# First two weight units in halves between parts of x, and four more units whose low half VectorE shares

## The chip, the cores and the metric

One program runs on the 8 cores of one Trainium2 chip. Each core takes 256 of the 2048 tokens and all weights; the cores exchange nothing. The metric is the device time of the slowest core, in microseconds (us). On a core, five engines work through instruction lists of their own, each in its written order, and wait for one another by semaphores: TensorE (PE), VectorE (DVE), ScalarE (ACT), GpSimd (POOL) and SyncE (SP), which here issues every DMA.

## The reference

One layer of a decoder trunk, in float32, with `d = 1024`:

```python
h = rms_norm(x, g1); z = h @ w_in                  # 17 blocks of 128 columns
zp, za, zg, zb, zc, zx = split(z)                  # 2, 3, 3, 3, 3, 3 blocks
ya = pool_mixer(zp, maps) * scale                  # running means over 2, 4, 8, 16 tokens
yb = silu(layer_norm(dwconv31(za * sigmoid(zg))))
yc = zb * dwconv3(zc * zx)
x = x + rms_norm(concat(ya, yb, yc) @ w_out)
x = x + rms_norm(cross_attention(rms_norm(x), rms_norm(mem)))   # 256 mem tokens, 4 heads
x = x + rms_norm(conv_ffn(rms_norm(x)))            # 2 x 2816 columns, 3 taps
```

## The kernel before

Activations lie with features on partitions; a core holds 288 token columns (256 and a halo of 32). Every product is made of three: each float32 operand is split into a rounded high half and the low half that remains, and TensorE adds high x high, high x low and low x high (`products`, L1219 to L1221). A **weight unit** is 128x1024 numbers, 512 KB: for the projections, one block of 128 output columns with its eight slices of 128 rows, so 24 matmuls. Units go in a fixed order: 0 to 16 are the blocks of `w_in` (gate and value of the three convolution chunks in turn, units 0 to 5; the pooling chunks, 6 and 7; then C, X and B of the three short convolutions, 8 to 16), 17 to 24 those of the keys, and so on.

A unit goes through four engines. SP loads it into one of seven `raw` slots (L382). ScalarE makes its high half (`weights_hi`, L448) in one of five `pair` slots, so unit u waits until the matmuls of unit u - 5 are done; it does so three units ahead of TensorE (`following`). GpSimd makes the low half (L415) by subtracting the high half from `raw`, and between the units adds the squares of mem (L424) and makes low halves of mem (L434). TensorE waits for the low half (`split_ready`). Of units 0 and 1, VectorE makes the second half of the low half (L816), GpSimd the first.

A result takes one of six PSUM banks in turn, and TensorE opens a bank only once its last user has released it: a pooling chunk's bank by `pooled_lo`, that of a short convolution's B by `sconv_lo` (both L807), others by a read of VectorE.

VectorE's list in the mixer: the low halves of x (L809), x's squares added up (L829), `rsqrt`, then `gated_values` for three chunks, `pool_chunk` for two (starting with L887, ending with L917), `pooled_lo(1)`, three `sconv_chunk` (starting with L863), and the keys. Into all of it are laid the 3 x 31 taps of the long convolution (`taps`, mostly L855), one or a few at a time where a wait would stand. ScalarE's list for block n of `w_in`: the high half of unit n + 3, squares and gains of mem, at n = 1, 4, 6 a gate's sigmoid (L525), at n = 10 and 12 the high half of a pooling result (L454, waiting for the end of its `pool_chunk`), and from n = 5 on a high half of mem.

At the start SP issues unit 0, x in two parts, and, after waits for these, the others; unit 5 stands behind mem and maps. The column sum of x's squares (`sum_x`) comes behind unit 1 on TensorE.

Of the kernel before, what the change touches and what calls it, by code (L numbers as in the profile page):

```python
# [24 lines left out]
F32 = mybir.dt.float32  # L25
F32R = mybir.dt.float32r
ALU = mybir.AluOpType
# [10 lines left out]
RAWS = 7  # L38
# [41 lines left out]
X_HALF = X_GAINS + KD // 2 * W  # L80
# [22 lines left out]
SUM_X_AT = 2  # L103
SUM_ATT_AT = 6
SHARED = 2
# [3 lines left out]
GATE_AT, MAPS_AT, POOLED_AT, SCONV_AT = (1, 4, 6), 10, (10, 12), 15  # L109
# [56 lines left out]
def build(nc, x, mem, par, maps, post, w_in, wk, wv, wq, wo, w_out, w_up, w_down, out):  # L166
    with ExitStack() as ctx:
# [105 lines left out]
        x_in = [sem(f"x_in{i}") for i in range(2)]  # L273
# [93 lines left out]
        def _(sp):  # L367
            def load(u):
                if u >= RAWS:
                    sp.wait_ge(lo_done, u - RAWS + 1)  # L370
                    if u - RAWS < SHARED:
                        sp.wait_ge(shared_lo, u - RAWS + 1)
# [23 lines left out]
            for u in range(5, len(UNITS)):  # L396
# [43 lines left out]
        def _(sc):  # L440
# [39 lines left out]
            for k in range(KD):  # L480
# [4 lines left out]
                if k == 2:  # L485
                    weights_hi(2)

            def mem_square(k):
# [5 lines left out]
                nc.scalar.activation(squares[:, k % 4, 0:M], mem_raw[:, k, :], ACT.Square).then_inc(mem_squared, 1)  # L494
                sc.wait_ge(mem_squared, k + 1)
# [979 lines left out]
```

## Time and profile before

| | us |
|---|---|
| median of 3 runs (420.78 to 421.12) | 420.92 |
| profiled execution | 419.73 |
| its span, core 0, the slowest (cores 416.0 to 417.9) | 417.9 |
| busy: PE, ACT, DVE, POOL | 394.9, 247.1, 217.2, 303.7 |

The span runs from the first to the last instruction of a core; what lies around it is 1.8 us. In a timeline row stand the start, the duration, the engine, the line, the operation with its output and inputs, the shape and the count; a bracket gives the idle time of the engine before it and what ended that. Matmuls overlap, so the step from one start to the next is their cost, not the duration.

### The profile page before, as it was taken

To read this page: it belongs to the slowest core of one execution; us is meant where nothing else is said; L and a number is where in the kernel's file an instruction comes from. 1 tells how busy PE (TensorE), PEld (TensorE's weight loads), DVE (VectorE), ACT (ScalarE), POOL (GpSimd) and SP (SyncE) were. 2 spreads that over 40 slices of the span, in tenths; PEclk is the share of its full clock that TensorE was granted. 3 is DMA by queue.
4 is the path that set the end of the run, shared out by engine and by line. 5 is a ranking of instruction groups with operands and counts; after the bars stand their busy time and mean duration, and the time that the engine had idled before them with its cause. 6 is when DMAs were issued, how large, how long until landed. Compare 5 with 4: busy or idle time off the path is not lost.

```text
span 417.9 us, 7598 instructions; the slowest of 8 cores (416.0 to 417.9 us)
## 1 busy us (share of the span) xinstructions
PE 394.9 (94%) x2914; PEld 375.9 (90%) x2914; DVE 217.2 (52%) x553; ACT 247.1 (59%) x433; POOL 303.7 (73%) x144
## 2 busy tenths in 40 slices
PE   0999989989999999999999999999999999999994
PEld 0899989988899899999999899999999999888883
DVE  1539999977521962661148745544555447000007
ACT  4789536444796485571846886655666555533422
POOL 2479999997559299322962998888888884999830
PEclk9999999999999999999999999999999999999998
DMA  6996565776438457411460776555565563676002
GB/s 166 288 328 228 162 186 153 211 224 181 143 101 209 144 143 207 156 52 52 140 211 5 245 206 200 169 189 190 171 196 165 187 190 114 183 221 199 2 0 102
DMA packets 19332, 69.16 MB, mean 165 GB/s; under 512 B 2144, under 2 KB 2656, under 8 KB 19168
## 3 DMA queue, kind: packets, MB, share of 16 engines
q1 hardware_dynamic: 19296, 68.67, 53.8%
q8 instruction: 23, 0.38, 0.4%
q14 instruction: 13, 0.11, 0.1%
HBM read 67.62 MB, written 1.05 MB: 164 GB/s over the span
## 4 chain that ended last, share of the span: by engine, by line
PE 72%; DVE 16%; DMA 5%; ACT 3%; issue 2%; SPq 1%; DVEq 0%
PE bank L1219 23%; PE bank L1220 22%; PE bank L1221 22%; DVE bank L855 6%; DMA raw<-w_in 3%; DMA x_gained<-x 2%; PE bank L1206 1%; ACT pair L448 1%; DVE hs L809 1%; PE bank L1252 1%; PE bank L1338 1%; DVE bank L943 1%; DVE work L1165 1%; DVE ys L1024 1%; DVE bank L899 1%
## 5 line engine op out<-in xcount | busy, mean ns | idle before, releaser
L415 POOL TENSOR_TENSOR pair<-raw,pair 128x1024 fp32r<-128x1024 f32 (+1 forms) x123 | 292.7, 2401 | 94.8 <-ACT pair L448 94.5
L448 ACT ACTIVATE pair<-raw 128x1024 fp32r<-128x1024 f32 x123 | 129.7, 1058 | 101.1 <-PE bank L1221 94.3
L1219 PE MATMUL bank<-hs,pair 128*128 128x258 f32 (+3 forms) x552 | 159.8, 290 | 14.5 <-DVE hs L809 10.5
L1220 PE MATMUL bank<-hs,pair 128*128 128x258 f32 (+3 forms) x552 | 158.3, 287 | 0.0
L1221 PE MATMUL bank<-hs,pair 128*128 128x258 f32 (+3 forms) x552 | 157.6, 286 | 0.0
L1219 PEld LDWEIGHTS bank<-hs,pair 128*128 128x128 f32 x552 | 105.5, 191 | 16.6 <-issue 10.7
L1220 PEld LDWEIGHTS bank<-hs,pair 128*128 128x128 f32 x552 | 105.6, 191 | 0.1
L1221 PEld LDWEIGHTS bank<-hs,pair 128*128 128x128 f32 x552 | 105.6, 191 | 0.0
L1219 PE MATMUL bank<-split,pair 128*128 128x258 f32 (+1 forms) x192 | 54.5, 284 | 1.8 <-DVE split L807 1.8
L1221 PE MATMUL bank<-split,pair 128*128 128x258 f32 (+1 forms) x192 | 54.3, 283 | 0.0
L1220 PE MATMUL bank<-split,pair 128*128 128x258 f32 (+1 forms) x192 | 54.1, 282 | 0.0
L1219 PE MATMUL bank<-pair,split 128*128 128x512 f32 (+1 forms) x142 | 51.5, 363 | 0.3 <-DVE split L807 0.3
L1221 PE MATMUL bank<-pair,split 128*128 128x512 f32 (+1 forms) x142 | 51.1, 360 | 0.0
L1220 PE MATMUL bank<-pair,split 128*128 128x512 f32 (+1 forms) x142 | 51.0, 359 | 0.0
L1130 DVE TENSOR_TENSOR work<-bank,work 128x258 f32<-128x258 f32 x44 | 18.4, 426 | 53.0 <-PE bank L1221 52.2
L855 DVE SCALAR_TENSOR_TENSOR bank<-work,par_const,bank 128x258 f32<-128x258 f32 x84 | 38.4, 483 | 0.1
L1219 PEld LDWEIGHTS bank<-split,pair 128*128 128x128 f32 x192 | 36.2, 189 | 2.4 <-DVE split L807 2.2
L1140 DVE SCALAR_TENSOR_TENSOR bank<-work,par_const,bank 128x256 f32<-128x256 f32 x88 | 36.4, 482 | 0.5 <-ACT bank L686 0.5
L1220 PEld LDWEIGHTS bank<-split,pair 128*128 128x128 f32 x192 | 36.3, 189 | 0.0
L1221 PEld LDWEIGHTS bank<-split,pair 128*128 128x128 f32 x192 | 36.2, 189 | 0.0
L454 ACT ACTIVATE split<-bank 128x256 fp32r<-128x256 f32 (+1 forms) x59 | 22.0, 382 | 20.7 <-DVE bank L917 7.0
L1219 PEld LDWEIGHTS bank<-pair,split 128*128 128x128 f32 x142 | 26.7, 188 | 4.8 <-DVE split L807 0.5
(129 smaller groups left out, 419.7 us busy)
## 6 DMA issues: line engine op xcount, KB each, us to landing
raw<-w_up SPq DMA_DIRECT2D x44, 512.0 KB, 3.8
raw<-w_down SPq DMA_DIRECT2D x22, 512.0 KB, 3.8
raw<-w_in SPq DMA_DIRECT2D x17, 512.0 KB, 8.5
raw<-wk SPq DMA_DIRECT2D x8, 512.0 KB, 3.5
raw<-wv SPq DMA_DIRECT2D x8, 512.0 KB, 3.6
raw<-w_out SPq DMA_DIRECT2D x8, 512.0 KB, 4.4
raw<-wq SPq DMA_DIRECT2D x8, 512.0 KB, 4.1
raw<-wo SPq DMA_DIRECT2D x8, 512.0 KB, 4.3
```

The source lines that it names most:

```text
L415: nc.gpsimd.tensor_tensor(pair[:, u % PAIRS, 1, 0:n], raw[:, u % RAWS, 0:n], pair[:, u % PAIRS, 0, 0:n].bitcast(F32), ALU.subtract).then_i ...
L448: nc.scalar.activation(pair[:, u % PAIRS, 0, :], raw[:, u % RAWS, :], ACT.Copy).then_inc(hi_done, 1)
L454: nc.scalar.activation(dst, src, ACT.Copy, scale=scale).then_inc(hi_ready[name], 1)
L809: ins = nc.vector.scalar_tensor_tensor(dst, src, scale, high.bitcast(F32), ALU.mult, ALU.subtract)
L855: do(nc.vector.scalar_tensor_tensor(dst, src, w, sums[k % 2], ALU.mult, ALU.add))
L899: do(nc.vector.tensor_tensor(sums[rows, 2 * n - 1:n_all], sums[rows, 2 * n - 1:n_all], copy[rows, n - 1:n_all - n], ALU.add))
L943: do(nc.vector.scalar_tensor_tensor(sums, src, w, sums, ALU.mult, ALU.add))
L1130: nc.vector.tensor_tensor(uf[:, j % 2, e, :], bank(job)[:, 0:TE], factor[:, 0:TE], ALU.mult).then_inc(free(job), 1)
L1140: ins = nc.vector.scalar_tensor_tensor(cv(j)[:, e, :], uf[:, j % 2, e, k:k + T], gain("ffn_conv_w", k * 2 * KF + e * KF + j), cv(j)[:, e, ...
L1219: nc.tensor.matmul(dst, sh, mh, start=first, stop=False)
L1220: nc.tensor.matmul(dst, sh, ml, start=False, stop=False)
L1221: return nc.tensor.matmul(dst, sl, mh, start=False, stop=last)
```

## The change

At the start, x is loaded in four parts and units 0 and 1 in two halves each, laid between them: half of 0, x's first two parts, half of 1, rest of 0, x's last two parts, rest of 1, then unit 2. SP no longer waits between them, and unit 5 stands ahead of mem. ScalarE, VectorE and TensorE follow the same order, so that TensorE works the first four slices of units 0 and 1, then the last four of both. VectorE makes the low halves of the first parts; of the rest, GpSimd and VectorE share unit 1, and they share units 2 to 4. `sum_x` comes behind unit 2.

In the mixer VectorE makes the second half of the low halves of units 13, 15, 17 and 18 (GpSimd the first): 13 and 15 ahead of the two `pool_chunk`, 17 and 18 ahead of the first two `sconv_chunk`. ScalarE takes the gates at n = 0, 3 and 5, ahead of mem's squares, and the gains of mem from n = 4 on. The table of fill matmuls has no entry for the first two jobs.

```diff
-X_HALF = X_GAINS + KD // 2 * W
+X_PARTS = 4
+X_CUTS = [0] + [X_GAINS + KD * W * i // X_PARTS for i in range(1, X_PARTS + 1)]
...
-SUM_X_AT = 2
+SUM_X_AT = 3
...
-SHARED = 2
+LATER_SHARED = [13, 15, 17, 18]
+HALF = BLOCK // 2
+POOL_COLS = {0: (HALF, BLOCK), 1: (HALF, BLOCK * 3 // 4), 2: (0, HALF), 3: (0, HALF), 4: (0, HALF), **{u: (0, HALF) for u in LATER_SHARED}}
+SHARED = [1, 2, 3, 4, *LATER_SHARED]
...
-GATE_AT, MAPS_AT, POOLED_AT, SCONV_AT = (1, 4, 6), 10, (10, 12), 15
+MEM_GAIN_AT = 4
+GATE_AT, MAPS_AT, POOLED_AT, SCONV_AT = (0, 3, 5), 10, (10, 12), 15
...
                     sp.wait_ge(lo_done, u - RAWS + 1)
-                    if u - RAWS < SHARED:
-                        sp.wait_ge(shared_lo, u - RAWS + 1)
+                    if u - RAWS in SHARED:
+                        sp.wait_ge(shared_lo, SHARED.index(u - RAWS) + 1)
+                    if u - RAWS < 2:
+                        sp.wait_ge(half_lo, u - RAWS + 1)
...
-            load(0)
-            sp.dma_start(x_gained[:, 0:X_HALF], x[:, 0:X_HALF]).then_inc(x_in[0], 16)
-            sp.dma_start(x_gained[:, X_HALF:X_GAINS + KD * W], x[:, X_HALF:X_GAINS + KD * W]).then_inc(x_in[1], 16)
-            sp.wait_ge(x_in[0], 16)
-            load(1)
...
+            load_half(0, 0)
+            load_x(0)
+            load_x(1)
+            load_half(1, 0)
+            load_half(0, 1)
+            load_x(2)
+            load_x(3)
+            load_half(1, 1)
             load(2)
-            sp.wait_ge(x_in[1], 16)
             sp.dma_start(par_const[:, :], par).then_inc(par_in, 16)
-            for u in range(3, 5):
+            for u in range(3, 6):
                 load(u)
             sp.dma_start(mem_raw, mem).then_inc(mem_in, 16)
             sp.dma_start(maps_raw[:, :], maps).then_inc(maps_in, 16)
-            for u in range(5, len(UNITS)):
+            for u in range(6, len(UNITS)):
...
 
                 pool.wait_ge(hi_done, u + 1)
-                n = BLOCK // 2 if u < SHARED else BLOCK
-                nc.gpsimd.tensor_tensor(pair[:, u % PAIRS, 1, 0:n], raw[:, u % RAWS, 0:n], pair[:, u % PAIRS, 0, 0:n].bitcast(F32),
+                cols = slice(*POOL_COLS.get(u, (0, BLOCK)))
+                nc.gpsimd.tensor_tensor(pair[:, u % PAIRS, 1, cols], raw[:, u % RAWS, cols], pair[:, u % PAIRS, 0, cols].bitcast(F32),
...
-            tables(LN_SET)
-            weights_hi(0)
-            for k in range(KD):
-                if k % (KD // 2) == 0:
-                    sc.wait_ge(x_in[k // (KD // 2)], 16)
-                hi("x", hs[:, 0, k, :], xs[:, k, :], x_gain[:, k:k + 1])
-            weights_hi(1)
...
+            def half_hi(u, i):
+                sc.wait_ge(raw_in[u] if i else half_in[u], 16)
+                cols = slice(i * HALF, (i + 1) * HALF)
+                nc.scalar.activation(pair[:, u, 0, cols], raw[:, u, cols], ACT.Copy).then_inc(hi_done if i else half_made, 1)
...
-                if k == 2:
-                    weights_hi(2)
...
+            tables(LN_SET)
+            half_hi(0, 0)
+            x_hi(0, KD // 2)
+            half_hi(1, 0)
+            half_hi(0, 1)
+            x_hi(KD // 2, KD)
+            half_hi(1, 1)
+            for k in range(KD):
+                if k in (2, 5):
+                    weights_hi(2 + k // 5)
+                x_square(k)
...
+
+            def mem_gain(k):
                 sc.wait_ge(mem_squared, k + 1)
                 nc.scalar.activation(mem_raw[:, k, :], mem_raw[:, k, :], ACT.Copy, scale=gain("mem_norm", k)).then_inc(mem_gained, 1)
...
-                if n not in (1, 2):
+                if n > 2:
                     following("in", c)
                 if n == 0:
+                    following("in", Z_ORDER[1])
                     sc.wait_ge(par_in, 16)
                     root_guess("sum_x", D, W)
-                    following("in", Z_ORDER[1])
                     tables(ACT.Sigmoid)
                     following("in", Z_ORDER[2])
+                if n in GATE_AT:
+                    j = GATE_AT.index(n)
+                    sc.wait_ge(gate_in, j + 1)
+                    gate = bank(("in", Z_GATE + j))[:, 0:W]
+                    nc.scalar.activation(gate, gate, ACT.Sigmoid).then_inc(gate_out, 1)
+                if n == 0:
                     mem_square(0)
                     mem_square(1)
                     sc.wait_ge(factor_made, 1)
                     nc.scalar.activation(factor2[:, :], factor[:, :], ACT.Square).then_inc(factor_squared, 1)
...
-                if n in GATE_AT:
-                    j = GATE_AT.index(n)
-                    sc.wait_ge(gate_in, j + 1)
-                    gate = bank(("in", Z_GATE + j))[:, 0:W]
-                    nc.scalar.activation(gate, gate, ACT.Sigmoid).then_inc(gate_out, 1)
+                if 0 <= n - MEM_GAIN_AT < KD:
+                    mem_gain(n - MEM_GAIN_AT)
...
+            def weights_lo(u, first, last, made, count, signal):
+
+                ve.wait_ge(made, count)
+                cols = slice(first, last)
+                nc.vector.tensor_tensor(pair[:, u % PAIRS, 1, cols], raw[:, u % RAWS, cols], pair[:, u % PAIRS, 0, cols].bitcast(F32),
+                                        ALU.subtract).then_inc(signal, 1)
...
+            def shared(u):
+                first, last = POOL_COLS[u]
+                weights_lo(u, *((HALF, BLOCK) if first == 0 else (last, BLOCK)), hi_done, u + 1, shared_lo)
...
+            weights_lo(0, 0, HALF, half_made, 1, half_lo)
+            x_lo(0, KD // 2)
+            weights_lo(1, 0, HALF, half_made, 2, half_lo)
+            x_lo(KD // 2, KD)
+            shared(1)
             for k in range(1, KD - 1):
+                if k in (2, 5):
+                    shared(2 + k // 5)
...
+            shared(4)
             rsqrt(factor[:, :], "sum_x", D, W)
...
-            pool_chunk(0)
-            pool_chunk(1)
+            for i in range(NP_):
+                shared(LATER_SHARED[i])
+                pool_chunk(i)
             pooled_lo(1)
             ve.wait_ge(factor_squared, 1)
             for j in range(NS_):
                 if j == NS_ - 1:
                     rsqrt(mem_factor[:, :], "sum_mem", D, M, lambda: taps(1), True)
                     ve.sem_inc(mem_root, 1)
+                if j < NS_ - 1:
+                    shared(LATER_SHARED[NP_ + j])
                 sconv_chunk(j)
...
-                if u < SHARED:
-                    pe.wait_ge(shared_lo, u + 1)
+                if u in SHARED:
+                    pe.wait_ge(shared_lo, SHARED.index(u) + 1)
...
+            first_two = [(("in", c), z_first(c)) for c in Z_ORDER[:2]]
+            banks = [filled(job, open_bank(job)) for job, _ in first_two]
+            for half in range(2):
+                for u, (job, f) in enumerate(first_two):
+                    if half:
+                        unit = split_ready(*job)
+                    else:
+                        pe.wait_ge(half_lo, u + 1)
+                        unit = pair[:, u, 0, :], pair[:, u, 1, :]
+                    for k in range(half * KD // 2, (half + 1) * KD // 2):
+                        if u == 0:
+                            pe.wait_ge(lo_ready["x"], k + 1)
+                        ins = products(banks[u][:, 0:W - f], block_of(unit, k), cut(halves(hs), every, k, slice(f, W)), k == 0, k == KD - 1)
+                    if half:
+                        ins.then_inc(job_done, 1)
```

## Rows read from the trace of the kernel before

**Rows 1.** The page: busy time, share, instructions; chain that ended last, by engine.
```profile
PE 394.9 (94%) x2914; PEld 375.9 (90%) x2914; DVE 217.2 (52%) x553; ACT 247.1 (59%) x433; POOL 303.7 (73%) x144
...
PE 72%; DVE 16%; DMA 5%; ACT 3%; issue 2%; SPq 1%; DVEq 0%
```

**Rows 2.** TensorE's timeline: start, us, line, operation, idle before and releaser.
```profile
9.82 0.58 PE L1219 MATMUL bank<-hs,pair 128*128 128x288 f32 x1 [9.82 <-DVE hs L809]
...
31.17 0.37 PE L1219 MATMUL bank<-hs,pair 128*128 128x288 f32 x1 [0.69 <-POOL pair L415]
...
40.61 0.28 PE L1219 MATMUL bank<-hs,pair 128*128 128x260 f32 x1
...
57.53 0.39 PE L1219 MATMUL bank<-hs,pair 128*128 128x258 f32 x1 [1.06 <-DVE split L807]
...
86.23 0.39 PE L1219 MATMUL bank<-split,pair 128*128 128x256 f32 x1 [1.45 <-DVE split L807]
```

**Rows 3.** VectorE's timeline in the mixer, same columns.
```profile
40.61 0.45 DVE L887 TENSOR_TENSOR bank<-bank,work 128x274 f32<-128x274 f32 x1
...
45.86 0.50 DVE L917 SCALAR_TENSOR_TENSOR bank<-bank,par_const,work 128x258 f32<-128x258 f32 x1
...
46.65 0.45 DVE L887 TENSOR_TENSOR bank<-bank,work 128x274 f32<-128x274 f32 x1
...
57.05 0.43 DVE L807 TENSOR_TENSOR split<-bank,split 128x258 fp32r<-128x258 f32 x1
57.40 0.42 DVE L863 TENSOR_TENSOR work<-bank,work 128x260 f32<-128x260 f32 x1
...
62.93 0.42 DVE L863 TENSOR_TENSOR work<-bank,work 128x260 f32<-128x260 f32 x1
```

**Rows 4.** Busy us by stretch, in the page's order of engines; last GB/s.
```profile
2.00:10.00 8.00, 0.18 (x1) 0.21 (x2) 1.54 (x3) 2.56 (x6) 1.77 (x1) 1.00 0.81 214
16.00:30.00 14.00, 13.46 (x98) 13.24 (x99) 4.80 (x12) 11.39 (x21) 9.77 (x6) 1.00 0.97 313
41.00:57.00 16.00, 14.88 (x119) 14.13 (x117) 15.31 (x38) 6.71 (x13) 16.00 (x13) 1.00 0.55 165
73.00:88.00 15.00, 13.42 (x111) 13.22 (x111) 14.79 (x39) 7.08 (x11) 15.00 (x7) 1.00 0.78 212
```

**Rows 5.** ScalarE's timeline, same columns.
```profile
8.51 3.52 ACT L454 ACTIVATE hs<-x_gained 128x288 fp32r<-128x288 f32 x8 [2.00 <-DMA x_gained<-x]
...
43.74 1.06 ACT L448 ACTIVATE pair<-raw 128x1024 fp32r<-128x1024 f32 x1 [0.77 <-PE bank L1221]
...
46.39 0.39 ACT L454 ACTIVATE split<-bank 128x258 fp32r<-128x258 f32 x1 [1.28 <-DVE bank L917]
...
46.98 1.05 ACT L448 ACTIVATE pair<-raw 128x1024 fp32r<-128x1024 f32 x1
...
49.83 1.06 ACT L448 ACTIVATE pair<-raw 128x1024 fp32r<-128x1024 f32 x1 [1.50 <-PE bank L1221]
...
57.22 2.00 ACT L448 ACTIVATE pair<-raw 128x1024 fp32r<-128x1024 f32 x2
```

**Rows 6.** GpSimd's timeline, same columns.
```profile
14.71 1.78 POOL L415 TENSOR_TENSOR pair<-raw,pair 128x512 fp32r<-128x512 f32 x1 [6.34 <-ACT pair L448]
...
27.92 0.74 POOL L424 TENSOR_TENSOR work<-work 128x256 f32<-128x256 f32 x1 [2.35 <-ACT work L494]
...
37.88 2.42 POOL L415 TENSOR_TENSOR pair<-raw,pair 128x1024 fp32r<-128x1024 f32 x1
...
44.03 2.42 POOL L415 TENSOR_TENSOR pair<-raw,pair 128x1024 fp32r<-128x1024 f32 x1
...
146.37 2.40 POOL L415 TENSOR_TENSOR pair<-raw,pair 128x1024 fp32r<-128x1024 f32 x1 [7.87 <-ACT pair L448]
```

**Rows 7.** VectorE's timeline: a low half with two SBUF operands, and two later ones.
```profile
14.66 0.69 DVE L816 TENSOR_TENSOR pair<-raw,pair 128x512 fp32r<-128x512 f32 x1 [1.98 <-ACT pair L448]
...
145.46 0.47 DVE L809 SCALAR_TENSOR_TENSOR hs<-x_gained,par_const,hs 128x258 fp32r<-128x258 f32 x1
...
146.72 2.32 DVE L809 SCALAR_TENSOR_TENSOR hs<-x_gained,par_const,hs 128x258 fp32r<-128x258 f32 x1 [0.79 <-ACT hs L454]
```

More of the change, by code:

```diff
@@ L270, in gain @@
             return parv[:, PAR_AT[name] + c:PAR_AT[name] + c + 1]
-        x_in = [sem(f"x_in{i}") for i in range(2)]
+        x_in = [sem(f"x_in{i}") for i in range(X_PARTS)]
+        half_in, half_made, half_lo = [sem(f"half_in{u}") for u in range(2)], sem("half_made"), sem("half_lo")
         par_in, maps_in, mem_in = sem("par_in"), sem("maps_in"), sem("mem_in")
@@ L470, in root_guess, with x_hi, x_square @@
                                      bias=constv[:, C_EXP:C_EXP + 1]).then_inc(guess_ready, 1)
-            tables(LN_SET)
-            weights_hi(0)
-            for k in range(KD):
-                if k % (KD // 2) == 0:
-                    sc.wait_ge(x_in[k // (KD // 2)], 16)
-                hi("x", hs[:, 0, k, :], xs[:, k, :], x_gain[:, k:k + 1])
-            weights_hi(1)
-            for k in range(KD):
+            def half_hi(u, i):
+                sc.wait_ge(raw_in[u] if i else half_in[u], 16)
+                cols = slice(i * HALF, (i + 1) * HALF)
+                nc.scalar.activation(pair[:, u, 0, cols], raw[:, u, cols], ACT.Copy).then_inc(hi_done if i else half_made, 1)
+            def x_hi(first, last):
+                for k in range(first, last):
+                    if k % (KD // X_PARTS) == 0:
+                        sc.wait_ge(x_in[k // (KD // X_PARTS)], 16)
+                    hi("x", hs[:, 0, k, :], xs[:, k, :], x_gain[:, k:k + 1])
+            def x_square(k):
                 if 3 <= k < KD - 1:
@@ L810, in lo, with x_lo @@
                 ins.then_inc(lo_ready[name], 1)
-            def second_half(u):
-                ve.wait_ge(hi_done, u + 1)
-                half = slice(BLOCK // 2, BLOCK)
-                nc.vector.tensor_tensor(pair[:, u, 1, half], raw[:, u, half], pair[:, u, 0, half].bitcast(F32), ALU.subtract)\
-                    .then_inc(shared_lo, 1)
-            second_half(0)
-            ve.wait_ge(x_in[0], 16)
-            for k in range(KD):
-                lo("x", k, hs[:, 1, k, :], xs[:, k, :], hs[:, 0, k, :], x_gain[:, k:k + 1])
-            second_half(1)
+            def weights_lo(u, first, last, made, count, signal):
[6 more added lines that the diff above has]
+                weights_lo(u, *((HALF, BLOCK) if first == 0 else (last, BLOCK)), hi_done, u + 1, shared_lo)
+            def x_lo(first, last):
+                for k in range(first, last):
+                    ve.wait_ge(x_in[k // (KD // X_PARTS)], 16)
+                    lo("x", k, hs[:, 1, k, :], xs[:, k, :], hs[:, 0, k, :], x_gain[:, k:k + 1])
+            weights_lo(0, 0, HALF, half_made, 1, half_lo)
[3 more added lines that the diff above has]
+            shared(1)
             for k in range(1, KD - 1):
+                if k in (2, 5):
+                    shared(2 + k // 5)
                 ve.wait_ge(x_squared, k + 1)
@@ L1257, in _ @@
             z_first = lambda c: Z_FIRST[c]
+            first_two = [(("in", c), z_first(c)) for c in Z_ORDER[:2]]
[13 more added lines that the diff above has]
+                        ins.then_inc(job_done, 1)
             for n, c in enumerate(Z_ORDER):
+                if n < 2:
+                    continue
                 if n == SUM_X_AT:
@@ L1262, in _ @@
                     column_sums("sum_mem", [(total[:, 0:M], mem_added, KD - 1)], M)
-                project("in", [(c,)], halves(hs), lo_ready["x"] if n == 0 else None, W, first=z_first)
+                project("in", [(c,)], halves(hs), None, W, first=z_first)
             for c in range(KD):
```

5 lines of the change are left out of this document (added).

## The prediction

> **What bounds the kernel now.** I began with the page: TensorE is busy for 94% of the span, yet 16% of the chain that ended last lies on VectorE [rows 1]. Which stretch that is, TensorE's timeline tells: looking for its brackets one finds the start (9.82 us of idle, then the first matmul), a wait of 0.69 us for GpSimd ahead of weight unit 5, and later waits that name VectorE's low halves, 1.06 us at 57.53 and 1.45 us at 86.23 [rows 2]. Those two are waits for a PSUM bank: the bank that unit 13 opens was that of the second pooling chunk and is released by `pooled_lo(1)`, which VectorE runs at 57.05 for 0.43 us [rows 3]. The busy times by stretch show why VectorE is late: 15.31 us of 16 and 14.79 us of 15 [rows 4]. So from about 41 to 86 us VectorE, in its written order, sets the time, and TensorE follows it through the banks; 86.23 is the last such place, and from there to the end TensorE hardly waits again. Whatever VectorE loses between 40.61 and 85 us, the end loses. What it gains before 40.61 counts only if it is not waited away.
>
> **The start.** In front of the first matmul lie all of unit 0 and half of x, 1.12 MB, which ScalarE has at 8.51 [rows 5]; TensorE follows 1.31 us later. After the change half a unit and a quarter of x, 0.57 MB, suffice. At 214 GB/s [rows 4] that is 2.6 us less, so the first matmul comes at some 7 us. The data of the first two units (2.24 MB) is then in at about 12.0 us, with no pause between x and the units. Taken through the new order with the durations of before, unit 1 ends at 15.6; unit 2 lands at 13.6 (313 GB/s, [rows 4]), its high half takes 1.06 us, its two low halves 1.8 us (GpSimd's half took 1.78 us beside VectorE's 0.69 us, [rows 6, 7]), so it starts at 16.5 and ends at 19.7. The column sum (0.75 us) stands behind it now, and units 3 and 4 end at 26.9; before, unit 4 ended 0.69 us ahead of 31.17, at 30.48 [rows 2].
> Unit 5 then waits. GpSimd adds squares of mem ahead of its low half, as it did before at 27.92 behind a wait for ScalarE [rows 6]. With the new order ScalarE makes them at about 25.0, the addition ends at 25.7, the low half (2.4 us) at 28.1. So unit 5 starts at 28.1 instead of 31.17: 3.1 us gained. The bounds are 0 (the transfers are no earlier) and 4.3 us (no wait at unit 5). The missing fill is worth nothing: the table has no entry for these two jobs.
> From unit 5 on, GpSimd (2.4 us for a low half and 0.7 us for the small operation behind it) and TensorE go in step, as they did. Unit 8, which began at 40.61 [rows 2], begins at 37.5 and ends, after 2.9 us, at 40.5.
>
> **The wait ahead of the first pooling chunk.** VectorE now does a half of unit 13 before `pool_chunk(0)`. It must wait for unit 13's high half, and ScalarE can't make that before unit 8's matmuls are done, because units 8 and 13 share a slot of `pair`. Before, it came at 43.74 [rows 5], 3.1 us *after* VectorE had started the chunk [rows 3]. Now it comes at 40.5, ends at 41.6, and only then VectorE works its half. A half cost 0.69 us, and the next operation followed after 0.63 us [rows 7]. Without anything else the chunk begins at 42.2 instead of 40.61: 1.6 us later. What VectorE had gained by earlier gates (some 5 us) is idle time in front of this wait. Bounds: 0.3 us (TensorE gains 4.3) to 4.7 us (it gains nothing).
>
> **Sharing with GpSimd.** The new halves subtract two SBUF operands on VectorE while GpSimd is at work, as it is for the whole 16 us of the stretch [rows 4]. A VectorE operation of that kind, 0.47 us at 145.46, took 2.32 us at 146.72, 0.35 us into a GpSimd operation of 2.40 us that started at 146.37 [rows 6, 7]: 1.85 us lost, to about the end of GpSimd's. Where VectorE's half came first (14.66 against 14.71), it took 0.69 us and GpSimd's 1.78. So each of the four halves costs between 0.63 us and about 2.6 us, by who is first. Unit 13: GpSimd begins the low half of unit 10 some 3.75 us after that of unit 8 ended (37.88 plus 2.42, then 44.03, [rows 6]); unit 13's high half is there 4.0 us after that point (unit 8's 2.9 us and 1.06 us), so VectorE comes about 0.3 us into it: 1.8 us more.
> The Trainium skill ("SBUF — State Buffer", section "Who interferes with whom") says that a VectorE instruction with two SBUF inputs contends with a GpSimd instruction reading SBUF, and that the one issued first keeps the shared port pair while the other is blocked altogether. The two rows agree with it in both orders. Had one only the row of the same shape (14.66), the sum below would be 8.4 us, not 12.3 us.
>
> **The wait ahead of the second chunk.** Unit 15's high half stands in ScalarE's queue behind the pooled high half, which waits for the end of `pool_chunk(0)`, and behind unit 14's. Before: the chunk's last operation ends at 46.36 [rows 3], the pooled high half starts at 46.39, unit 14's at 46.98 [rows 5]; unit 14's takes 0.95 us of the queue, two small operations on mem some 0.7 us, unit 15's 1.06 us. That makes 49.7 where VectorE would start the second chunk at 46.65: 3.1 us of wait, because VectorE waits for ScalarE, which waited for VectorE. Bounds: 2.7 us (no mem work between) and 4.3 us (unit 15 as late as before, 49.83 plus 1.06). With the half's 0.63 us, and 0.4 us for a small GpSimd operation that is then under way (0 to 1.9), 4.1 us.
>
> **The third and the fourth half.** Unit 17's high half comes second of the two that start at 57.22 and last 2.00 us, behind the second pooled high half [rows 5]: ready at 59.2 where VectorE goes on at 57.40, 1.8 us of wait. GpSimd, by then waiting for ScalarE itself, starts unit 16's low half one high half (0.95 us) earlier, so VectorE comes 0.95 us into its 2.4 us: 1.25 us more. With 0.63 us: 3.7 us (bounds 1.3 and 4.4). Unit 18's high half needs unit 13's matmuls (57.53 plus 3 us and 1.1 us, 61.6), and VectorE gets there at 62.93, so no wait: 0.63 us and 0.5 us for GpSimd (0 to 1.9), 1.1 us. GpSimd's own saving of 0.6 us in each unit lies beside TensorE's wait for VectorE and counts for nothing.
>
> **Sum.** 1.6 + 1.8 (unit 13), 4.1 (15), 3.7 (17), 1.1 (18): 12.3 us later at VectorE's release of the bank that TensorE waits for at 86.23, which becomes 98.5. Behind it both engines go as before. The profiled execution took 419.73 us (span 417.9 and 1.8 us around it) and would take 432.0. The median of the runs shown is 420.92, 1.2 us above that execution, so I forecast 433.2 us.
>
> **Rivals.**
> *No block by GpSimd*: VectorE is always first, as at 14.66. Then 3.9 us fall away (1.8, 0.4, 1.25, 0.5): 8.4 us, 429.3 us. For it: three GpSimd pieces in this stretch are short. Against: 146.72, on this very chain.
> *Only the first wait is real*: ScalarE's order turns out to let units 15 and 17 through in time. Then 1.6 and three times 0.63 us remain, with one block of 1.8: 5.3 us, 426.2 us. Against: 46.39, 49.83 and 57.22, all of which stand behind VectorE's own results.
> *Faster*: VectorE finds unit 13's high half made when it gets there. This decides: if unit 8 were done by 37 us, the chunk could start 1.9 us before 40.61, which pays the three other halves; then VectorE keeps its early gates and TensorE its 3.1 us, 417.8 us. Against: that is 6.5 us ahead of before where the start gives at most 4.3, and the waits of units 15 and 17 would have to be gone as well.
> *All phases bad*: the blocks of units 15 and 18 are full ones, 1.5 and 1.4 us more, and TensorE gains 1 us less: 16.2 us, 437.1 us.
>
> **How the numbers follow.** The forecast 0.55, no block 0.2, only the first wait 0.08, faster 0.05, all bad 0.12. From 427.8 (no block, and a start 1.5 us better than thought) to 437 us the range holds the forecast, the first rival and most of the last. Differences under 0.2% (0.84 us) can't be told from no change: faster 0.05, same 0.03, slower 0.92.
>
> **What would show it.** Right: VectorE idle ahead of its new 128x512 operations, for ScalarE's high half, some 5 us at the first, 3 us at the second, 2 us at the third; one of them 1.8 us or longer; TensorE idle for VectorE ahead of unit 13 for several us, and at 98 us rather than 86 the last such wait; the first matmul at 7 us, unit 5 at 28. Wrong: the first pooling operation before 40.6, or TensorE's waits on VectorE gone.

## The result and the profile after

The changed kernel takes 443.75 us in the median of four runs, the kernel before 421.02 us beside it: a ratio of 1.0527, interval 1.0513 to 1.0542. The forecast was 433.2 us, in a range that ended at 437.0 us. It went slower, as forecast, but by 22.7 us instead of 12.3. In some executions of most of these kernels one or more pairs of cores show a lower granted clock (mostly about 0.92) and take some 10 us or more longer; below, spans are those of cores that were not so disturbed.

The first view to open is the list of cores, of the profiled execution of the changed kernel (442.57 us): span, and mean granted TensorE clock.

```profile
core 0: 440.6 us, clock 0.970
core 1: 431.4 us, clock 0.987
core 2: 440.8 us, clock 0.975
core 3: 431.0 us, clock 0.987
core 4: 431.2 us, clock 0.982
core 5: 430.8 us, clock 0.980
core 6: 440.6 us, clock 0.972
core 7: 431.1 us, clock 0.985
```

Before, the slowest span was 417.9 us. Now five cores are about 13.2 us above that, which is nearly the forecast, and three 22.8 us. The time of a run is that of its slowest core. Core 1 shows the first kind, core 2 the second. The rows of before are those of core 0, which was late: on the eight cores the first matmul then started at 8.44 to 9.87 us and the first pooling chunk at 38.73 to 40.61, and against its own span before (416.2) core 1 lost 15.2 us.

VectorE's timeline in the mixer, core 1, after (start, us, line, operation, idle before and releaser), the lines of the four new halves and of one chunk's first operation, which answer to [rows 3]:

```profile
44.14 1.97 DVE L853 TENSOR_TENSOR pair<-raw,pair 128x512 fp32r<-128x512 f32 x1 [7.23 <-ACT pair L466]
46.04 0.44 DVE L936 TENSOR_TENSOR bank<-bank,work 128x274 f32<-128x274 f32 x1
...
55.13 0.79 DVE L853 TENSOR_TENSOR pair<-raw,pair 128x512 fp32r<-128x512 f32 x1 [2.96 <-ACT pair L466]
...
68.50 1.95 DVE L853 TENSOR_TENSOR pair<-raw,pair 128x512 fp32r<-128x512 f32 x1 [1.84 <-ACT pair L466]
...
75.92 0.68 DVE L853 TENSOR_TENSOR pair<-raw,pair 128x512 fp32r<-128x512 f32 x1
```

The same on core 2:

```profile
43.78 11.31 DVE L853 TENSOR_TENSOR pair<-raw,pair 128x512 fp32r<-128x512 f32 x1 [7.24 <-ACT pair L466]
55.01 0.44 DVE L936 TENSOR_TENSOR bank<-bank,work 128x274 f32<-128x274 f32 x1
...
64.11 1.29 DVE L853 TENSOR_TENSOR pair<-raw,pair 128x512 fp32r<-128x512 f32 x1 [2.96 <-ACT pair L466]
...
77.97 1.96 DVE L853 TENSOR_TENSOR pair<-raw,pair 128x512 fp32r<-128x512 f32 x1 [1.84 <-ACT pair L466]
```

Waits and later halves are alike; one line differs. The half of unit 13, an operation of 0.69 us alone, takes 1.97 us on core 1 and 11.31 us on core 2. GpSimd's timeline on core 2 in that time:

```profile
42.77 2.41 POOL L433 TENSOR_TENSOR pair<-raw,pair 128x1024 fp32r<-128x1024 f32 x1
45.13 0.75 POOL L442 TENSOR_TENSOR work<-work 128x256 f32<-128x256 f32 x1
45.83 0.75 POOL L452 TENSOR_TENSOR split<-ys,split 128x256 fp32r<-128x256 f32 x1
46.52 2.39 POOL L433 TENSOR_TENSOR pair<-raw,pair 128x1024 fp32r<-128x1024 f32 x1
...
53.80 0.74 POOL L452 TENSOR_TENSOR split<-ys,split 128x256 fp32r<-128x256 f32 x1
62.50 2.35 POOL L433 TENSOR_TENSOR pair<-raw,pair 128x1024 fp32r<-128x1024 f32 x1 [7.96 <-ACT pair L466]
```

VectorE comes 1.01 us into the operation of 42.77. It does not get its turn at the end of that one, nor between the eight that follow without a break; it ends at 55.09, 0.55 us after GpSimd has run out of work (53.80 plus 0.74). On core 1 VectorE gets its turn at the first change-over, and GpSimd's operation behind it shows that:

```profile
43.14 2.43 POOL L433 TENSOR_TENSOR pair<-raw,pair 128x1024 fp32r<-128x1024 f32 x1
45.50 1.22 POOL L442 TENSOR_TENSOR work<-work 128x256 f32<-128x256 f32 x1
```

Here VectorE got in at the change-over, and the small operation took 1.22 us instead of 0.75. VectorE had come 1.00 us into GpSimd's operation, so it came at the same point on both cores.

TensorE's timeline on core 2, the lines that answer to [rows 2]:

```profile
6.98 0.58 PE L1271 MATMUL bank<-hs,pair 128*128 128x288 f32 x1 [6.98 <-DVE hs L846]
...
17.90 0.40 PE L1271 MATMUL bank<-hs,pair 128*128 128x288 f32 x1 [1.14 <-POOL pair L433]
...
30.06 0.37 PE L1271 MATMUL bank<-hs,pair 128*128 128x288 f32 x1 [1.40 <-POOL pair L433]
...
66.67 0.59 PE L1271 MATMUL bank<-hs,pair 128*128 128x260 f32 x1 [14.52 <-DVE split L844]
76.19 0.58 PE L1271 MATMUL bank<-hs,pair 128*128 128x258 f32 x1 [4.50 <-DVE split L844]
...
109.07 0.39 PE L1271 MATMUL bank<-split,pair 128*128 128x256 f32 x1 [1.44 <-DVE split L844]
```

The first matmul starts 2.84 us earlier than in [rows 2], unit 5 only 1.11 us earlier, and the wait that stood at 86.23 stands at 109.07, 22.84 us later, which is as much as the span lost (440.8 against 417.9). On core 0 itself unit 5 gained 1.42 us (29.75 now), and on core 1 it is later than before (30.43, was 29.54). On core 1 the last wait stands at 99.60:

```profile
57.19 0.39 PE L1271 MATMUL bank<-hs,pair 128*128 128x260 f32 x1 [4.21 <-DVE split L844]
66.72 0.58 PE L1271 MATMUL bank<-hs,pair 128*128 128x258 f32 x1 [4.86 <-DVE split L844]
...
99.60 0.39 PE L1271 MATMUL bank<-split,pair 128*128 128x256 f32 x1 [1.45 <-DVE split L844]
```

So three things were to be explained: why VectorE is held so long on some cores, what the waits cost without that, and why the start gained less than forecast.

### The profile page after: what moved, and what is told of

Its sections match the earlier page's. It is cut to its first block, busy times and chain, and to the rows that moved or that the text cites. A ratio compares the mean times of both kernels' runs of the same rounds, so it can differ in the third digit from the quotient of the medians.

```text
span 440.8 us, 7630 instructions; the slowest of 8 cores (430.8 to 440.8 us)
## 1 busy us (share of the span) xinstructions
PE 399.9 (91%) x2914; PEld 380.0 (86%) x2914; DVE 234.9 (53%) x561; ACT 246.6 (56%) x435; POOL 296.9 (67%) x144
## 4 chain that ended last, share of the span: by engine, by line
PE 72%; DVE 17%; ACT 3%; issue 2%; DMA 2%; POOL 1%; SPq 1%; DVEq 0%; ACTq 0%
PE bank L1271 23%; PE bank L1272 22%; PE bank L1273 22%; DVE bank L904 4%; DVE pair L853 3%; DMA raw<-w_in 2%; ACT pair L466 2%; PE bank L1258 1%; PE bank L1304 1%; DVE hs L846 1%; POOL pair L433 1%; PE bank L1407 1%; DVE bank L992 1%; DVE work L1217 1%; DVE ys L1076 1%
## 5 line engine op out<-in xcount | busy, mean ns | idle before, releaser
L433 POOL TENSOR_TENSOR pair<-raw,pair 128x1024 fp32r<-128x1024 f32 (+1 forms) x123 | 285.0, 2333 | 122.3 <-ACT pair L466 110.4
L1271 PE MATMUL bank<-hs,pair 128*128 128x258 f32 (+3 forms) x552 | 162.2, 294 | 31.4 <-DVE split L844 19.6
L466 ACT ACTIVATE pair<-raw 128x1024 fp32r<-128x1024 f32 x121 | 127.6, 1058 | 96.6 <-PE bank L1273 95.9
L1272 PE MATMUL bank<-hs,pair 128*128 128x258 f32 (+3 forms) x552 | 160.1, 290 | 0.0
L1273 PE MATMUL bank<-hs,pair 128*128 128x258 f32 (+3 forms) x552 | 159.4, 289 | 0.0
L1271 PEld LDWEIGHTS bank<-hs,pair 128*128 128x128 f32 x552 | 107.6, 195 | 34.1 <-DVE split L844 20.4
L1272 PEld LDWEIGHTS bank<-hs,pair 128*128 128x128 f32 x552 | 107.7, 195 | 0.1
L1273 PEld LDWEIGHTS bank<-hs,pair 128*128 128x128 f32 x552 | 107.5, 195 | 0.0
L1192 DVE SCALAR_TENSOR_TENSOR bank<-work,par_const,bank 128x256 f32<-128x256 f32 x88 | 36.4, 482 | 0.8 <-ACT bank L723 0.8
```

Source lines behind the costliest of these rows:

```text
L433: nc.gpsimd.tensor_tensor(pair[:, u % PAIRS, 1, cols], raw[:, u % RAWS, cols], pair[:, u % PAIRS, 0, cols].bitcast(F32), ALU.subtract).the ...
L466: nc.scalar.activation(pair[:, u % PAIRS, 0, :], raw[:, u % RAWS, :], ACT.Copy).then_inc(hi_done, 1)
L1192: ins = nc.vector.scalar_tensor_tensor(cv(j)[:, e, :], uf[:, j % 2, e, k:k + T], gain("ffn_conv_w", k * 2 * KF + e * KF + j), cv(j)[:, e, ...
L1271: nc.tensor.matmul(dst, sh, mh, start=first, stop=False)
L1272: nc.tensor.matmul(dst, sh, ml, start=False, stop=False)
L1273: return nc.tensor.matmul(dst, sl, mh, start=False, stop=last)
```

## The experiments

**Is it GpSimd that holds the half of unit 13?** e1 lets GpSimd pause behind unit 10's low half until VectorE has made its half. e2 takes the second operand of the four later halves out of SBUF: they subtract a PSUM bank in place of the high half, so that four half low halves are not computed.

```
e1:  if u == 10:
         pool.wait_ge(shared_lo, 5)
e2:  nc.vector.tensor_tensor(pair[:, u % PAIRS, 1, cols], raw[:, u % RAWS, cols],
                             ps[SCRATCH[0]][:, 0:HALF], ALU.subtract)
```

> The changed kernel, with one wait more: GpSimd, behind the low half of unit 10, waits until VectorE has made its half of unit 13. Theory (VectorE's two-operand half waits for GpSimd's whole unbroken run of operations, 42.8 to 54.5 us, on the cores that lose the first change-over): with a gap in the run at about 45.1 us the half takes at most 2.4 us on all eight cores instead of 11.3 us on three, the spans of the cores come within 1 us of each other near 431 us, time 432 to 434.5 us. Rival (the 11.3 us come from something else, an operand or a transfer that is late): the half still takes some 11 us on some cores, time near 443 us.

> The changed kernel, but VectorE's halves of units 13, 15, 17 and 18 subtract a PSUM bank's contents instead of the high half, so one operand lies in SBUF (these low halves are left out of the computation). Theory (the second SBUF operand is what GpSimd blocks): each half takes 0.6 to 0.8 us on every core, no 11 us and no 2 us operation; against the undisturbed cores of the changed kernel (431 us) 2.6 us of blocks fall away: spans near 428.5 us, time 429.5 to 431 us; the waits for the high halves stay (7.2, 3.0 and 1.8 us of VectorE's idle time). Rival (the half is late for another reason): 11 us and 2 us operations stay, time near 443 us.

e1: 433.06 us, spans of 430.7 to 431.3 us on all eight cores, the half 1.96 to 2.02 us on all of them. Over its four executions the spans are 430.4 to 432.4 us, so no long hold shows in any. The half on VectorE's timeline, core 2 of e1:

```profile
43.25 2.02 DVE L855 TENSOR_TENSOR pair<-raw,pair 128x512 fp32r<-128x512 f32 x1 [7.23 <-ACT pair L468]
```

GpSimd's operation behind unit 10's low half, on the same core's timeline:

```profile
45.35 0.74 POOL L444 TENSOR_TENSOR work<-work 128x256 f32<-128x256 f32 x1 [0.62 <-DVE pair L855]
```

A pause of 0.62 us on GpSimd takes some 9.6 us off the slow cores. e2: the waits stay and every half takes 0.68 or 0.69 us on all eight cores; on VectorE's timeline of core 6:

```profile
42.74 0.69 DVE L862 TENSOR_TENSOR pair<-raw,bank 128x512 fp32r<-128x512 f32 x1 [7.26 <-ACT pair L466]
...
52.64 0.69 DVE L862 TENSOR_TENSOR pair<-raw,bank 128x512 fp32r<-128x512 f32 x1 [3.03 <-ACT pair L466]
...
66.05 0.69 DVE L862 TENSOR_TENSOR pair<-raw,bank 128x512 fp32r<-128x512 f32 x1 [1.87 <-ACT pair L466]
```

It takes 430.67 us, with spans of 427.7 to 428.9 us. So it takes a second operand in SBUF beside GpSimd's work to be held; nothing else in VectorE's list makes the hold.

**The waits and the start, each by itself.** e3 keeps the four waits for ScalarE's high halves and gives the halves back to GpSimd; e4 drops both and keeps only the start. In both, `LATER_SHARED` is empty, and the third and fourth place are changed in the same way.

```
e3:  -shared(LATER_SHARED[i])                e4:  -shared(LATER_SHARED[i])
     +ve.wait_ge(hi_done, WAITED[i] + 1)
```

> The changed kernel with VectorE's four waits for the high halves of units 13, 15, 17 and 18 in their places, but without the four halves themselves: GpSimd makes these low halves whole. Theory (the waits are most of the loss on the undisturbed cores: the first chunk 3.1 us later than before, then 3.0 and 1.8 us): VectorE reaches the bank of the last wait 8 us later than before, time 428 to 430 us. Rival (the port makes the loss, and the waits lie beside TensorE's work): 418 to 421 us.

> The changed kernel without the four later halves and without their waits: the new start, the shared units 1 to 4, the new order on ScalarE. Theory (the start gains and the mixer part loses all of it): VectorE starts the first pooling chunk at 36 to 37 us instead of 40.6, GpSimd's low halves then bind, TensorE's last wait for VectorE comes at about 83 us instead of 86.2: time 417 to 418.5 us, faster than before. Rival (the start gains nothing that lasts, as unit 5 began only 1.1 us earlier): 419.7 to 421 us.

e3: spans of 424.7 to 426.8 us, 425.9 in the mean; with the 1.8 us that lie around a span, the slowest of these cores gives 428.6 us, within the expected 428 to 430. e4: 417.11 to 418.66 us, ratio 0.9931 (0.9914 to 0.9948), spans of 414.6 to 415.3 us in the profiled execution. Set one on the other, the mean spans over all executions make this ladder (before: the executions taken beside e1 to e4; the last line: the profiled execution of the changed kernel):

| Kernel | span, us | step |
|---|---|---|
| before | 417.4 | |
| new start alone (e4) | 415.2 | -2.2 |
| and the four waits (e3) | 425.9 | +10.7 |
| and four halves with one operand in PSUM (e2) | 428.5 | +2.6 |
| and held for one GpSimd operation (e1) | 431.1 | +2.6 |
| and held to the end of GpSimd's run (cores 0, 2, 6) | 440.7 | +9.6 |

The new start is worth more to the time of a run than to the mean core, 2.9 us by e4's ratio, since it is the slowest core that counts. The waits are the largest step: 7.2, 3.0 and 1.8 us of idle time, 12 in all. Behind the first of them stands VectorE's first chunk; on core 6 it starts in e4 and in e3 at:

```profile
36.42 0.45 DVE L936 TENSOR_TENSOR bank<-bank,work 128x274 f32<-128x274 f32 x1
...
43.98 0.45 DVE L937 TENSOR_TENSOR bank<-bank,work 128x274 f32<-128x274 f32 x1 [7.21 <-ACT pair L467]
```

**Do the parts add up, and is the place of the halves to blame?** b1 is the kernel before with its old start and the four later halves. b2 is the whole change with each half behind the chunk that it preceded.

```
b1:  -pool_chunk(0)                      b2:  -shared(LATER_SHARED[i])
     -pool_chunk(1)                            pool_chunk(i)
     +for i in range(NP_):                    +shared(LATER_SHARED[i])
     +    second_half(LATER_SHARED[i])
     +    pool_chunk(i)
```

> The kernel before with its old start, and only the mixer's part of the change: VectorE makes half of the low halves of units 13, 15, 17 and 18. Theory: the end of the first wait is set by ScalarE's list (unit 13's high half), not by when VectorE arrives, so the start part of the change was lost inside that wait. Then this kernel is within about 1.5 us of the whole change on cores that are not starved (spans of 431 to 432.5, about 433.5 to 435 us), and about 10 us more where the half of unit 13 is starved. Rival: the two parts add up. Then the spans are 417.9 + 10.9 + 2.2 + 2.7 = 433.7 us (about 436.5 us), and the difference to the whole change is the 2.7 us that the start part is worth alone. A half that takes over 5 us on some core shows that the starvation needs no new start.

> The whole change, but each of the four halves stands behind the chunk of VectorE's that it preceded. Theory: the waits for ScalarE's high halves cost 10.9 us only because of the halves' place in VectorE's list. The first chunk then starts at about 36.8 us as it does with the new start alone, the waits shrink to 0 to 1 us each, and what is left is four halves of 0.7 to 2 us: spans of 415.2 + 3 to 6 = 418 to 421 us, about 420.5 to 424 us. Rival: the units are late whatever the place, because ScalarE's list runs ahead of nothing, and VectorE waits about as long one chunk later: spans of 426 us and more. Starvation by GpSimd (a half of 5 us and more) can add up to 10 us on single cores in either.

b1: 435.56 us in its one execution without a long hold, with spans of 430.9 to 433.8 us, mean 432.3. VectorE reaches the first wait at 40.7 us in the mean over the cores of the profiled executions, 4.2 us later than in the changed kernel, but its half begins only 1.2 us later (44.9 against 43.7). So of the 4.2 us by which the new start brings VectorE there earlier, 3.0 are idle time in the wait, whose end ScalarE's list sets. The mean span follows that, 1.2 us above e1's. Of the 2.2 us that the new start is worth alone in the mean, about 1 us is so lost. By the slowest core less is: 435.56 us against e1's 433.06, one execution each, is 2.5 of 2.9 us. The mechanism of the theory is there, but the time lies between its forecast (433.5 to 435 us) and the rival's (about 436.5), so part of the start's gain comes through. In the profiled execution one core held the half of unit 13 for 11.51 us, so the hold does not need the new start.

b2: on cores without a long hold 421.4 to 422.6 us, a little above the forecast of 418 to 421 (single cores at 428.0 to 429.0 us in executions without a trace stay unexplained). The waits are gone to 0.9 us, but the halves cost more: 2.10, 1.92, 1.01 and 2.78 us on core 3, each 0.7 us alone. With 0.9 that is 8.7 us, and the span is 7 us above e4's. On four cores of the profiled execution the half of unit 13 was held for 16.11 to 17.02 us, longer than in the changed kernel, since GpSimd's run went on longer, to 60.58 us on core 4 instead of 54.54; that it did because the chunk ahead was done and ScalarE's list could go on is argued, not shown. The whole run takes 436.1 us at best. VectorE's timeline on core 4 of b2:

```profile
44.12 17.01 DVE L853 TENSOR_TENSOR pair<-raw,pair 128x512 fp32r<-128x512 f32 x1 [0.90 <-ACT pair L466]
```

So neither place makes the halves pay: what GpSimd saves lies beside other work, what VectorE spends does not.

**What kept unit 5.** b3 is e4 with the addition for mem one step later, `MEM_ADD_AT` 4 instead of 3.

> The new start alone, with the addition for mem one step later, so that unit 5's low half no longer stands behind it on VectorE's or GpSimd's list. The prediction had unit 5 start on TensorE at 28.1 us; it started at 30.1 to 30.2. Theory: the addition ahead of it is what kept it: unit 5 starts at 28.2 to 28.8 us. If TensorE's start sets the end, the time is 416.2 to 416.6 us; if VectorE's arrival at its first chunk sets it, the time stays at 417.1 to 418.0 us. Rival: unit 5 waits for its own load or high half: it stays at 30 us and so does the time.

Unit 5 has no wait in b3 (1.41 us in e4, at 29.82 on core 6), though unit 2 starts at 18.58 us, 0.94 later than there, and unit 5 stands three units behind it; in e4 unit 2 started at 17.64 and unit 5 could have started at 28.41 (29.82 less the wait), 10.77 us later, so b3's unit 5 starts at about 29.35, worked out so; the expected 28.2 to 28.8 us was missed. The time is 416.33 us, ratio 0.9884 (0.9864 to 0.9904). It is the fastest version here: 4.6 us below the kernel before. The case of the expectation in which VectorE's arrival at its first chunk sets the time fell: the chunk starts no earlier than in e4 (36.5 against 36.4 us in the mean over the cores), and the time is still shorter.

**What makes VectorE lose for so long?** Five kernels. Four are probes, the kernel before with operations put ahead of all its work, and their times say nothing of the change. In p1 GpSimd runs four or six operations and VectorE comes 0.6 to 3.3 us into the run.

> The kernel before with twelve probes put ahead of all its work (some 100 to 200 us longer, which says nothing of the change). In each GpSimd runs unbroken two-operand subtractions, six of mixed width (1024, 256, 256, 1024, 256, 1024 columns) or four of 1024, and VectorE, one to five short operations after the go, runs one 128x512 subtraction with both operands in SBUF; in the last two probes one operand lies in PSUM. The prediction's rule: VectorE's subtraction is held to the end of the one GpSimd operation under way: at most 2.4 + 0.7 = 3.1 us, in every probe on every core. Rival: it is held until GpSimd's run ends or pauses: up to the rest of the run, 6 to 9 us, in every probe. Third: at each change-over either may win: durations in steps of GpSimd's operations, different between cores and probes, some near 2 us and some of 5 us and more. With one operand in PSUM: about 0.7 us in all three.

All 80 subtractions (ten probes on eight cores) took 0.94 to 2.57 us, with one operand in PSUM 0.69 us. The prediction's rule holds there, and the long hold of the kernel does not occur. p2 lengthens the run, adds satisfied waits, ScalarE and loads:

> The kernel before with 24 probes put ahead of all its work (some 400 us longer, which says nothing of the change). Each has twelve subtractions on GpSimd (1024, 256, 256 columns, four times over), and VectorE comes in after the sixth of them and one or two short operations, with one 128x512 subtraction whose operands lie in SBUF. Four kinds, three times each with both delays: bare; with a satisfied wait and a signal at each GpSimd operation, as in the kernel; the same with ScalarE copying 128x1024 meanwhile; and with two loads of 512 KB as well. The first probes showed 0.94 to 2.57 us on all cores, where the changed kernels lost in 8 of 24 cases at unit 13 (11 to 17 us). Theory one, a long run of GpSimd is enough: all four kinds show some of 5 us and more. Theory two, it takes the waits: only the bare ones stay under 3 us. Theory three, it takes other engines' traffic: only the last two kinds, or the last, show 5 us and more. Theory four, none of these: all 192 (24 on 8 cores) stay under 3.2 us, and what makes VectorE lose stays open.

All 192 took 1.48 to 2.17 us: theory four. VectorE came in 8.1 to 8.8 us after the run had begun. In the kernel GpSimd had been at work without a pause since 26.84 us when VectorE came at 43.78, 16.9 us. So d1 shortens that run in the kernel and p3 lengthens it in the probe.

```
d1:  -pool.wait_ge(hi_done, u + 1)
     +pool.wait_ge(hi_done, u + 1 if u != 8 else 12)
p3:  RUN = [1024, 256] * 12          # GpSimd; VectorE: probe_op >= 14, then one or two short operations
```

> The whole change, and GpSimd waits before unit 8's low half until unit 11's high half is done: a pause of some 2 us at about 36.7 us, 5 us before VectorE's half of unit 13. GpSimd's unbroken run ahead of that half is then 5 us long instead of 17, with the same operations around it. Theory: a long run makes VectorE lose; then every core has a half of 1.2 to 2.6 us, spans of 430.5 to 433 us on all cores in all executions. Rival: the length of the run ahead does not matter; then about a third of the cores (8 of 24 so far) show a half of 8 us and more and spans of 438 us and more.

> The kernel before with twelve probes put ahead of its work (some 500 us longer, which says nothing of the change). GpSimd runs 24 subtractions without a break (1024 and 256 columns in turn, each with waits that are satisfied and a signal), and VectorE comes in after the 14th, some 21 us into the run, with one 128x512 subtraction; the second operands lie in the raw buffers in half of the probes and in the split pairs, as in the kernel, in the others. Theory that the length of GpSimd's unbroken run decides: part of the 96 subtractions take 5 us and more, up to the 13 us that are left of the run. Theory that the kind of operand decides: only those on split pairs do. Rival, that something else in the kernel decides: all take under 3.2 us.

d1: unit 13's half takes 2.12 to 2.18 us on all eight cores, 6.9 us after the pause on core 3. That is as the theory said. But on core 3 the half of unit 15, which was held in no earlier trace, now is, 18.1 us after the pause; the other seven cores came 18.0 to 18.1 us after it and were not held. The pause on GpSimd's timeline, core 3 of d1:

```profile
38.66 2.36 POOL L433 TENSOR_TENSOR pair<-raw,pair 128x1024 fp32r<-128x1024 f32 x1 [2.03 <-ACT pair L466]
```

And the two halves on VectorE's, same core:

```profile
45.52 2.18 DVE L853 TENSOR_TENSOR pair<-raw,pair 128x512 fp32r<-128x512 f32 x1 [9.08 <-ACT pair L466]
...
56.72 6.39 DVE L853 TENSOR_TENSOR pair<-raw,pair 128x512 fp32r<-128x512 f32 x1 [2.96 <-ACT pair L466]
```

Two of the four executions have one core at 438.5 and 438.7 us (440.3 and 440.5 us in all), two have none (435.0 and 435.8). p3 shows the hold in isolation: 15 of 96 subtractions took 14.07 to 14.75 us, to the end of GpSimd's run, all twelve on core 6 and one each on cores 0, 1 and 4. Raw buffers or split pairs as second operands make no difference (8 and 7 of 48). The view of one source line, for the subtraction on raw buffers (number, shortest, median and longest ns, first and last start), core 6:

```profile
L852 DVE TENSOR_TENSOR raw<-raw x6: 14077/14413/14748, 29.7 to 365.3; 128x512 f32<-128x512 f32 x6
```

The same line on core 5:

```profile
L852 DVE TENSOR_TENSOR raw<-raw x6: 1478/1810/2146, 29.7 to 364.7; 128x512 f32<-128x512 f32 x6
```

p4 varies only how far into the run VectorE comes.

> The kernel before with 32 probes put ahead of its work (some 1.2 ms longer). GpSimd runs the same 24 subtractions as in the last probes, and VectorE's subtraction comes in after the 2nd, 4th, 6th, 8th, 10th, 12th, 14th or 18th, that is some 3 to 28 us into the unbroken run, with the run's other 33 to 8 us still ahead. So far none of 80 was held longer than the operation under way with up to 4 us of run ahead of it, none of 192 with 8 us, and 15 of 96 with 21 us (12 of these on one core, all of whose twelve were). Theory that the length of the run ahead decides: none of 5 us and more after the 2nd, 4th and 6th (up to about 10 us into the run), some after the 12th and later, and the core that always lost does so from one point on. Rival, that it takes a core's own state, whatever the length: a core that loses does so after 2 operations as after 18, for the whole rest of the run (33 us after 2, 8 us after 18).

After 2 to 14 of the 24 operations (3.7 to 22 us into the run) none of 224 was held; after the 18th all 32, on all eight cores, to the end of the run. VectorE's timeline on core 0 of p4, after the 14th and after the 18th:

```profile
475.37 0.48 DVE L849 MEMSET bank<- 128x512 f32 x1 [21.26 <-POOL split L423]
475.89 2.14 DVE L851 TENSOR_TENSOR raw<-raw 128x512 f32<-128x512 f32 x1
...
555.62 0.48 DVE L849 MEMSET bank<- 128x512 f32 x1 [27.21 <-POOL split L423]
556.14 8.78 DVE L851 TENSOR_TENSOR raw<-raw 128x512 f32<-128x512 f32 x1
```

The idle time in brackets is about how long GpSimd had then been running. So in the probes how far into GpSimd's run VectorE comes decides, more than the core: none was held up to 19 us, 15 of 128 near 22 us (p3 and p4 together), all at 27.5 us and later. Whether the time, the number of operations done or what is left of the run counts, these probes do not separate. What stays open is also where the point lies in the kernel. There 8 of 24 were held at unit 13, some 17 us into the run (3, 1 and 4 cores in the profiled executions of the change, b1 and b2), earlier than in the probes. And where VectorE got its turn at unit 13, its next half came 27.7 to 29.2 us into GpSimd's run on 16 cores (5 of the change, 7 of b1, 4 of b2) and was held on none, though all 32 probes that late were. So a turn of VectorE's seems to count as a pause of GpSimd's; but in d1 the half of unit 15 was held 9 us after such a turn, and no probe was held that early. What decides in the kernel is not settled.

## Why the prediction was right or wrong

- *VectorE's list from 41 to 86 us sets the end*: right. Against [rows 2], the wait at 86.23 moved by 13.37 us on core 1 and 22.84 us on core 2, and the spans by 13.5 and 22.9 us against 417.9.
- *First matmul at 7 us*: 6.98 and 7.08 us, right. *Unit 5 at 28.1*: wrong, 30.06 and 30.43. Two terms were too short. Unit 2 started at 17.90 instead of 16.5, since its data, put at 13.6, held ScalarE up to 14.94; and the addition for mem, put at 25.0, began at 26.84 us behind ScalarE's squares of 26.06, so that unit 5's low half, next on GpSimd, began at 27.54 and TensorE waited 1.40 us. b3 shows that the addition was what it waited for. The start alone is worth 2.9 us of time, near the 3.1 forecast, but not through that step, so the nearness is in part luck.
- *The wait ahead of the first chunk*: the mechanism was right, the size was not. Unit 13's high half was there at about 44.1 us on core 1 instead of 41.6, because it follows from unit 5. The chunk began at 46.04, 5.4 us later than in [rows 3], where 1.6 plus 1.8 were forecast: 2.0 us too little, the miss of unit 5 carried on.
- *The second, third and fourth half*: 2.96 us of wait (3.1) and 0.79 us; 1.84 (1.8) and 1.95 us; no wait (none) and 0.68 us. Less the 0.06 us by which the next operation overlaps each, that makes 3.7, 3.7 and 0.6 us, for 4.1, 3.7 and 1.1 forecast. With the 5.4 of the first the sum is 13.4 us, on the five cores without a long hold.
- *Sharing with GpSimd*: here the prediction failed. "So each of the four halves costs between 0.63 us and about 2.6 us, by who is first" took [rows 6, 7] for the whole rule: VectorE is held "to about the end of GpSimd's". That row, 2.32 us at 146.72, had been taken 0.35 us into GpSimd's first operation after a pause of 7.87 us. At unit 13 GpSimd had not paused for 16.9 us, and its list went on without a gap to 54.54, so the hold lasted 11.3 us. The upper bound should have been the distance to GpSimd's next pause. The prediction had read GpSimd's 16.00 us of 16 in [rows 4], but only as the reason that there would be one operation to wait for. On each slow core 9.4 us come from this term, and as one slow core is enough, so do 9.4 of the 22.7 us of the result.
- The Trainium skill ("SBUF — State Buffer", section "SBUF: two separate sides") says that of a VectorE operation with two SBUF inputs and a GpSimd operation that reads SBUF, the one that starts first gets the shared pair for the whole instruction and the other fully blocks. The runs agree that the other blocks; for how long, the measurement decides: 11.31 us, over nine of GpSimd's instructions. With one operand in PSUM there was no block (0.69 us in e2).
- *The sum*: e1, the change without the long hold, takes 433.06 us, and 433.2 was forecast. That is nearer than the terms deserve: the first half was put 2.0 us too low and the others 0.9 us too high.
- *The rivals*: the one with all phases bad ended at 437.1 us, from the same bound for a block, and so could not reach the result. None had VectorE held over several operations. The faster one asked for a first wait that falls away; b2, which nearly has that, is still 7 us slower than e4 by the halves and 0.9 us of wait.

## What to carry to other kernels

As these runs show it, a VectorE instruction with two operands in SBUF can cost the whole way to GpSimd's next pause, not only the operation under way, where GpSimd has a backlog (16.9 us of it here), so that is the upper bound to price: look in its timeline for how long it has run without an idle bracket, and how far the next one is. Where such an instruction is needed, keep one operand in PSUM or let GpSimd wait for it; a pause of 0.62 us saved some 9.6 here. Before work is moved from an engine that follows to the one that sets the time, check also what that engine must wait for in its new order: three waits on ScalarE cost 10.7 us, the halves themselves 2.6.

## What the runs showed of the hardware

- The hold can last as long as GpSimd has work: 11.31 us in the changed kernel, 17.02 us in b2, 14.75 us in p3. All 56 holds in the traces (9 in kernels, 47 in probes) ended 0.55 us after the end of GpSimd's last operation of the run, none at an earlier change-over. Equal programs that reached that point within 0.1 us of each other had it on some cores and not on others, and, by the spans, on other cores in the next execution.
- TensorE's granted clock fell behind its long waits on core 2: in the stretch of 73 to 88 us 0.77 in the mean on core 2, 1.00 in [rows 4]. The busy times by stretch of core 2, after:

```profile
75.00:80.00 5.00, 3.81 (x17) 3.81 (x18) 3.10 (x5) 2.58 (x4) 2.99 (x2) 0.50 0.02 5
```

In those 5 us the level is 0.50, 1.2 GHz. TensorE had waited 14.52 us ahead of 66.67 and 4.50 us ahead of 76.19. What this costs by itself was not measured; the end moved by no more than VectorE's release of the bank did (22.84 and 22.9 us).
